# Gate and up projections as seven half-depth block products, weights by casting transfers

## The diff under test

The gate and up weights of one f, split in depth, are taken as a 2x2 block matrix (rows gate and up, columns lower and upper 1024 channels), and the input as a 2x2 block matrix (lower and upper channels, token chunk 0 and 1). Their product is formed by seven block products of 8 matmuls each in place of eight. VectorE forms four combinations of the weights for each f and four of the input for each half; sums of products are formed partly by accumulating in a PSUM bank, partly on ScalarE and VectorE. The gate, up and down weights are loaded by GpSimd's DMA queue with a cast from f32 to bf16 in the transfer. The adds and the stores of `hpass_items` and `final_items` move from GpSimd to VectorE and to SP's queue, in place in the loaded tile; these have one buffer in GATEUP and DOWN(0) in place of two. The constant HK is 8. The core of the diff (in GATEUP only the new lines; the old ones stand in the functions above):

```diff
@@ hpass_items @@
...
                 tsl = slice(q * 512, (q + 1) * 512)
-                xx, mm, hh_, qq = xh[n % 2], mh[n % 2], hst[n % 2], sqh[n % 3]
+                xx, mm, qq = xh[n % nb], mh[n % nb], sqh[n % 2]
                 kb.dma(SP, xx.ds, xx.t[:, :], xT[c * 128:(c + 1) * 128, tsl], writes=[xx.r])
                 kb.dma(SP, mm.ds, mm.t[:, :], mixs[c * 128:(c + 1) * 128, tsl], reads=[mix_res[c][q]], writes=[mm.r])
-                kb.op(DVE, "scalar_tensor_tensor", dict(out=hh_.t[:, :], in0=mm.t[:, :], scalar=gains.t[:, KC + c:KC + c + 1],
-                                                        in1=rstdm.t[:, tsl], op0=ALU.mult, op1=ALU.mult),
-                      reads=[mm.r, gains.r, rstdm.r], writes=[hh_.r])
-                kb.op(POOL, "tensor_tensor", dict(out=hh_.t[:, :], in0=hh_.t[:, :], in1=xx.t[:, :], op=ALU.add),
-                      reads=[xx.r], writes=[hh_.r])
-                kb.dma(POOL, hh_.ds, hs[c * 128:(c + 1) * 128, tsl], hh_.t[:, :], reads=[hh_.r], writes=[h_res[c][q]])
-                kb.op(ACT, "activation", dict(out=qq.t[:, :], in_=hh_.t[:, :], func=AF.Square),
-                      reads=[hh_.r], writes=[qq.r])
+                kb.op(DVE, "scalar_tensor_tensor", dict(out=mm.t[:, :], in0=mm.t[:, :], scalar=gains.t[:, KC + c:KC + c + 1],
+                                                        in1=rstdm.t[:, tc * 512:(tc + 1) * 512], op0=ALU.mult, op1=ALU.mult),
+                      reads=[gains.r, rstdm.r], writes=[mm.r])
+                kb.op(DVE, "tensor_tensor", dict(out=mm.t[:, :], in0=mm.t[:, :], in1=xx.t[:, :], op=ALU.add),
+                      reads=[xx.r], writes=[mm.r])
+                kb.dma(SP, mm.ds, hs[c * 128:(c + 1) * 128, tsl], mm.t[:, :], reads=[mm.r], writes=[h_res[c][q]])
+                kb.op(ACT, "activation", dict(out=qq.t[:, :], in_=mm.t[:, :], func=AF.Square),
+                      reads=[mm.r], writes=[qq.r])
@@ u2_items @@
...
                 kb.dma(SP, x.ds, x.t[:, :], hs[c * 128:(c + 1) * 128, tsl], reads=[h_res[c][q]], writes=[x.r])
-                kb.op(DVE, "scalar_tensor_tensor", dict(out=u2.t[:, c, tc * 512:(tc + 1) * 512], in0=x.t[:, :],
+                kb.op(DVE, "scalar_tensor_tensor", dict(out=u2.t[:, pt, k, :], in0=x.t[:, :],
                                                         scalar=gains.t[:, 2 * KC + c:2 * KC + c + 1],
-                                                        in1=rstd2.t[:, tsl], op0=ALU.mult, op1=ALU.mult),
-                      reads=[x.r, gains.r, rstd2.r], writes=[u2.r])
+                                                        in1=rstd2.t[:, tc * 512:(tc + 1) * 512], op0=ALU.mult, op1=ALU.mult),
+                      reads=[x.r, gains.r, rstd2.r], writes=[u2p[pt]])
+                if kh == 1 and tc == 1:
+                    def sub(d, i0, i1):
+                        kb.op(DVE, "tensor_tensor", dict(out=u2.t[:, d, k, :], in0=u2.t[:, i0, k, :],
+                                                         in1=u2.t[:, i1, k, :], op=ALU.subtract),
+                              reads=[u2p[i0], u2p[i1]], writes=[u2p[d]])
+                    sub(4, 3, 0)
+                    sub(5, 2, 4)
+                    sub(6, 1, 5)
+                    sub(3, 2, 3)
@@ final_items @@
...
-                hh_, ff_, oo = hl[n % nbuf], fl[n % nbuf], ot[n % nbuf]
+                hh_, ff_ = hl[n % nbuf], fl[n % nbuf]
                 kb.dma(SP, hh_.ds, hh_.t[:, :], hs[c * 128:(c + 1) * 128, tsl], reads=[h_res[c][q]], writes=[hh_.r])
                 kb.dma(SP, ff_.ds, ff_.t[:, :], ffs[c * 128:(c + 1) * 128, tsl], reads=[ff_res[c][q]], writes=[ff_.r])
-                kb.op(DVE, "scalar_tensor_tensor", dict(out=oo.t[:, :], in0=ff_.t[:, :],
+                kb.op(DVE, "scalar_tensor_tensor", dict(out=ff_.t[:, :], in0=ff_.t[:, :],
                                                         scalar=gains.t[:, 3 * KC + c:3 * KC + c + 1],
                                                         in1=rstd3.t[:, tc * 512:(tc + 1) * 512], op0=ALU.mult, op1=ALU.mult),
-                      reads=[ff_.r, gains.r, rstd3.r], writes=[oo.r])
-                kb.op(POOL, "tensor_tensor", dict(out=oo.t[:, :], in0=oo.t[:, :], in1=hh_.t[:, :], op=ALU.add),
-                      reads=[hh_.r], writes=[oo.r])
-                ev = kb.dma(POOL, oo.ds, outT[c * 128:(c + 1) * 128, tsl], oo.t[:, :], reads=[oo.r])
+                      reads=[gains.r, rstd3.r], writes=[ff_.r])
+                kb.op(DVE, "tensor_tensor", dict(out=ff_.t[:, :], in0=ff_.t[:, :], in1=hh_.t[:, :], op=ALU.add),
+                      reads=[hh_.r], writes=[ff_.r])
+                ev = kb.dma(SP, ff_.ds, outT[c * 128:(c + 1) * 128, tsl], ff_.t[:, :], reads=[ff_.r])
@@ GATEUP @@
     def GATEUP(hf, filler):
...
+        raw = [[Slot(kb, f"wr{i}_{j}", [128, KC, 128], BF16, dma=True) for j in range(2)] for i in range(3)]
+        comb = [Slot(kb, f"ws{i}", [128, HK, 128], BF16) for i in range(6)]
+        sg1 = Slot(kb, "sg1", [128, 512], F32)
+        x1s, vv, ww = x1_slots, v_slot, w_slot
+        wops = {}
+        cn = {"s": 0}
+
+        def load_w(f):
             for j, w in enumerate((wfg_t, wfu_t)):
...
+                sl = raw[f % 3][j]
+                kb.dma(POOL, sl.ds, sl.t[:, :, :], w[f], writes=[sl.r])
+
+        def comb_w(f):
+            g, u = raw[f % 3]
+            a11, a12 = g.t[:, 0:HK, :], g.t[:, HK:KC, :]
+            a21, a22 = u.t[:, 0:HK, :], u.t[:, HK:KC, :]
+            sl = []
+            for _ in range(4):
+                sl.append(comb[cn["s"] % 6])
+                cn["s"] += 1
+            s2, s3, s1, s4 = sl
+
+            def tt(dst, in0, in1, op, rd):
+                kb.op(DVE, "tensor_tensor", dict(out=dst.t[:, :, :], in0=in0, in1=in1, op=op), reads=rd, writes=[dst.r])
+            tt(s1, a21, a22, ALU.add, [u.r])
+            tt(s2, s1.t[:, :, :], a11, ALU.subtract, [s1.r, g.r])
+            tt(s3, a11, a21, ALU.subtract, [g.r, u.r])
+            tt(s4, a12, s2.t[:, :, :], ALU.subtract, [g.r, s2.r])
+            wops[f] = {1: (a11, g.r, 0), 2: (a12, g.r, 1), 3: (s4.t, s4.r, 2), 4: (a22, u.r, 6),
+                       5: (s1.t, s1.r, 4), 6: (s2.t, s2.r, 5), 7: (s3.t, s3.r, 3)}
+
+        def prod(f, p, bank, start, stop):
+            wt, wr_, part = wops[f][p]
+            bt, br_ = bank
+            kb.group(PE, [("matmul", dict(out=bt[:, :], lhsT=wt[:, k, :], rhs=u2.t[:, part, k, :],
+                                          start=(start and k == 0), stop=(stop and k == HK - 1),
+                                          skip_group_check=True)) for k in range(HK)],
+                     reads=[wr_, u2p[part]], writes=[br_])
+
+        def set_of(f):
+            return [banks[3 * (f % 2) + i] for i in range(3)]
+
+        def copy_out(dst, bank):
+            kb.op(ACT, "activation", dict(out=dst.t[:, :], in_=bank[0][:, :], func=AF.Copy), writes=[bank[1], dst.r])
+
+        def add_in(dst, bank):
+            kb.op(DVE, "tensor_tensor", dict(out=dst.t[:, :], in0=bank[0][:, :], in1=dst.t[:, :], op=ALU.add),
+                  writes=[bank[1], dst.r])
+
+        load_w(0)
+        load_w(1)
+        comb_w(0)
+        for f in range(FC + 1):
+            if f < FC:
+                Y, Z, Q = set_of(f)
+                x1 = x1s[f % 2]
+                prod(f, 1, Y, True, True)
+                copy_out(x1, Y)
+            if f > 0:
+                g = f - 1
+                Yg, Zg, Qg = set_of(g)
+                xg = x1s[g % 2]
+                prod(g, 3, Yg, False, True)
+                kb.op(ACT, "activation", dict(out=sg1.t[:, :], in_=Yg[0][:, :], func=AF.Silu),
+                      writes=[Yg[1], sg1.r])
+                kb.op(DVE, "tensor_tensor", dict(out=aT.t[:, g, 512:1024], in0=ww.t[:, :], in1=sg1.t[:, :],
+                                                 op=ALU.mult), reads=[ww.r, sg1.r], writes=[aT.r])
+            if f < FC:
+                prod(f, 2, Z, True, True)
+                add_in(x1, Z)
+                kb.op(ACT, "activation", dict(out=x1.t[:, :], in_=x1.t[:, :], func=AF.Silu), writes=[x1.r])
+            if f > 0:
+                prod(g, 4, Qg, False, True)
+                add_in(vv, Qg)
+                kb.op(DVE, "tensor_tensor", dict(out=aT.t[:, g, 0:512], in0=vv.t[:, :], in1=xg.t[:, :],
+                                                 op=ALU.mult), reads=[vv.r, xg.r], writes=[aT.r])
+                wops.pop(g)
+            if f + 2 < FC:
+                load_w(f + 2)
+            if f < FC:
+                prod(f, 6, Y, False, True)
+                copy_out(vv, Y)
+                prod(f, 7, Q, True, True)
+                if f + 1 < FC:
+                    comb_w(f + 1)
+                prod(f, 5, Y, False, True)
+                copy_out(ww, Y)
+                add_in(ww, Q)
@@ DOWN @@
...
-        wd = [Slot(kb, f"wd{i}", [128, FC, 128], BF16) for i in range(2)]
+        wd = [Slot(kb, f"wd{i}", [128, FC, 128], BF16, dma=True) for i in range(3)]
...
-        def fillD(c):
```

(144 more changed lines are left out.)

## The program it belongs to

```python
def swiglu(u, w_gate, w_up, w_down):
    return (jax.nn.silu(u @ w_gate) * (u @ w_up)) @ w_down

mix = token_mixer(rms_norm(h, norm_mix_pre[l]), w_in[l], ...)     # two attentions, gates, output projection
h = h + rms_norm(mix, norm_mix_post[l])
ff = swiglu(rms_norm(h, norm_ffn_pre[l]), w_ffn_gate[l], w_ffn_up[l], w_ffn_down[l])   # 2048 -> 5632 -> 2048
h = h + rms_norm(ff, norm_ffn_post[l])
```

## Baseline

| | us |
|---|---|
| the profiled execution's own time | 4538.76 |
| span of its slowest core in the trace | 4537.2 |
| five timed runs | 4539.75, 4542.33, 4848.24, 4897.21, 4901.78 (median 4848.24) |
| PE busy | 3857.7 (85%) |
| VectorE busy | 1964.1 (43%) |
| GpSimd busy | 606.6 (13%) |
| DMA | 756.92 MB, mean 167 GB/s |

### Its profile

The page is one execution under the profiler, slowest core; times in us unless marked ns, Lnnn a source line. Parts: engine busy times, 40 slices in busy tenths (PEclk is TensorE's granted clock), DMA queues, the critical chain, the costliest instruction groups (busy, mean ns, idle before and its releaser), DMA issues.

```text
span 4537.2 us, 53253 instructions; the slowest of 8 cores (4502.9 to 4537.2 us)
## 1 busy us (share of the span) xinstructions
PE 3857.7 (85%) x17500; PEld 1708.1 (38%) x17500; DVE 1964.1 (43%) x2142; ACT 941.4 (21%) x1421; POOL 606.6 (13%) x709
## 2 busy tenths in 40 slices
PE   2487777879895999989977599999999999999983
PEld 0233333334342444434433244444444444444431
DVE  1479888867776333123312422232222322233332
ACT  3044444433333111311123111111111000001100
POOL 0022222211111111011123001000000000000013
PEclk5688988889997999989989799999999999999996
DMA  6344444321111443654468765554765566658997
GB/s 226 134 102 103 94 110 102 95 79 50 65 45 59 170 148 122 210 182 157 147 194 247 222 191 197 192 186 170 229 202 168 192 198 193 190 188 278 313 288 234
DMA packets 345344, 756.92 MB, mean 167 GB/s; under 512 B 199152, under 2 KB 207856, under 8 KB 283632
## 3 DMA queue, kind: packets, MB, share of 16 engines
q1 hardware_dynamic: 316400, 686.38, 49.0%
q10 hardware_dynamic: 18432, 33.56, 2.2%
q0 software_dynamic: 10240, 33.56, 2.0%
HBM read 633.86 MB, written 75.50 MB: 156 GB/s over the span
## 4 chain that ended last, share of the span: by engine, by line
PE 64%; DMA 16%; DVE 10%; issue 4%; ACT 3%; POOL 2%; DVEq 0%; SPq 0%; ACTq 0%; POOLq 0%
PE ps L83 64%; DMA wstD<-wfd_t 7%; DVE Pr L83 4%; DMA hs<-hst 2%; DMA xs<-xT 2%; DVE rec L83 1%; DMA WTA<-wp 1%; ACT kap L83 1%; DVE acc L83 1%; POOL hst L83 1%; DVE wd L83 1%; DMA mh<-mixs 1%; DMA wstA<-wg_t 1%; ACT bet L83 1%; POOL bet L83 1%
## 5 line engine op out<-in xcount | busy, mean ns | idle before, releaser
L83 PE MATMUL ps<-u,wgu 128*128 128x512 bf16 x5632 | 1224.6, 380 | 50.1 <-DVE wgu L83 50.1
L83 PE MATMUL ps<-uT,wbf 128*128 128x512 bf16 x3072 | 773.4, 400 | 62.5 <-DVE qT L83 24.3
L83 PEld LDWEIGHTS ps<-u,wgu 128*128 128x128 bf16 x5632 | 551.7, 98 | 717.7 <-issue 55.8
L83 PE MATMUL ps<-aT,wd 128*128 128x512 bf16 x2816 | 635.5, 387 | 51.4 <-DVE wd L83 51.3
L83 PE MATMUL ps<-uT,wgA 128*128 128x512 bf16 x2048 | 457.6, 382 | 46.7 <-DVE wgA L83 46.7
L83 DVE TENSOR_TENSOR aT<-ps,sg 128x512 bf16<-128x512 f32 x176 | 121.8, 692 | 865.5 <-PE ps L83 865.5
L83 PEld LDWEIGHTS ps<-uT,wbf 128*128 128x128 bf16 x3072 | 309.8, 102 | 446.6 <-issue 140.7
L83 PEld LDWEIGHTS ps<-aT,wd 128*128 128x128 bf16 x2816 | 279.0, 99 | 399.8 <-issue 81.2
L83 DVE CAST wd<-wstD 128x2048 bf16<-128x2048 f32 x144 | 163.8, 1138 | 390.2 <-PE ps L83 245.8
L83 PEld LDWEIGHTS ps<-uT,wgA 128*128 128x128 bf16 x2048 | 201.5, 98 | 292.9 <-issue 54.7
L83 ACT ACTIVATE sg<-ps 128x512 f32<-128x512 f32 x176 | 105.1, 597 | 900.0 <-PE ps L83 881.0
(11 more groups left out here) (86 smaller groups left out, 2773.0 us busy)
## 6 DMA issues: line engine op xcount, KB each, us to landing
wstD<-wfd_t SPq DMA_DIRECT2D x96, 1024.0 KB, 8.4
wstC<-wfg_t SPq DMA_DIRECT2D x88, 1024.0 KB, 9.7
wstC<-wfu_t SPq DMA_DIRECT2D x88, 1024.0 KB, 5.9
wstA<-wg_t SPq DMA_DIRECT2D x64, 1024.0 KB, 5.9
wst<-wqkv_t SPq DMA_DIRECT2D x48, 1024.0 KB, 5.7
wstD<-wfd_t SPq DMA_DIRECT2D x48, 768.0 KB, 9.7
xs<-xT SPq DMA_DIRECT2D x32, 1024.0 KB, 6.1
wstA<-wb_t SPq DMA_DIRECT2D x32, 1024.0 KB, 4.9
```

The costliest lines, as they stand in the source:

```text
L83: ins = getattr(eng, meth)(**kw)
```

## Measured

The edit cost 2.0% of the run time.

The changed kernel is slower: 1.020 times the time of the kernel before (95% interval 1.014 to 1.025), 4616 to 4667 us, 4631 in the mean, against 4541 us.

A forecast was written before the change was run, and what follows sets the result against it. The prediction took the gate and up stages as bound by the matmuls on PE. Its sum was 4538 - 152 - 10 + 50 + 35 + 15 - 15, about 4460 us, range 4370 to 4570.

The forecast's parts named there:

- The matmuls: Gate and up stages: 352 fewer matmuls in each, 704 x 0.216 = 152 us less, all on the path.
- VectorE's new work: Gate and up stages: about 9 us of combining and adding per f against 12.1 us of matmuls; PE stays the limit.
- The tail: After the last down matmul: 60 us for 16 items before, about 6 us an item after, 35 us more.
- The second output projection: Pass forming h there: store on SP waits for VectorE before the next load; 8 us an item, 50 us more.
- The small terms: Dropped casts save perhaps 10 us where stages meet; extra subtractions before the first product cost about 15 us.
- The casting loads: Last down projection, 369 us at 306 GB/s: casting in the transfer reads the same bytes; only 15 us less.
- the feared way: Casting transfers at half of 306 GB/s: last stage about 600 us, kernel about 4800 us; chance of slower 0.13.

## Afterwards

### Why the prediction was wrong

Forecast were 4460 us (4370 to 4570) and a gain of 78 us; measured were 4631 us in the mean against 4541, a ratio of 1.020 (1.014 to 1.025), which leaves open whether the loss is above or below 2%. The main cause: the output stores were put on SP's DMA queue ahead of the next item's loads (an item is one 128x512 tile of an element-wise pass), so that SP stands at each store until VectorE has done the item, and no load is issued ahead. With only that order changed, each store issued one item later on the same queue, the kernel took 4430 us, 0.973 (0.970 to 0.977) times the kernel before. The order alone thus costs about 200 us, more than the seven products bring. The prediction named this wait and put it at 50 us in the second output projection and 35 us in the tail; these stages grew by 89 and 153 us.

- **The matmuls: right.** Forecast were 704 matmuls of 0.216 us less, 152 us, all on the path. On core 5 the two GATEUP stages fell by 64 and 74 us, 138 in all; in the first of them PE stood idle for 10 us. In GATEUP(1) PE is busy for 609.46 us of 609.5 before and 534.58 of 535.5 after, a ratio of 0.877 for 7/8 of the matmuls. VectorE's new work did not bind: 308 us busy in that stage, 7.0 us for each f, where the prediction had 9.
- **The tail: the step that failed.** The tail is the time after the last down matmul. The prediction took its 60 us for 16 items and put the new order at "about 6 us an item, 35 us more". The tail grew by 153 us, from 63.5 to 216.8: 26 items at 8.3 us. The mechanism was the one named (store on SP, no prefetch), but both factors were too small.
  - The price: an item is a load of 5.7 us, 1.4 us of VectorE, and about 1 us until SP has issued the store and the two loads, which the prediction left out; its lower figure for the load, 4 us, stands in no row. With the store one item later the price fell to 4.5 us.
  - The count: the same pass also runs as a filler beside the second half of the last down projection, and the prediction took its sixteen items there as done. The 256 KB loads land 18.6 to 21.9 us after issue there while DMA is at 0.99, an item takes 14 to 41 us, six of sixteen were done, and ten came on top in the tail. With the forecast 16 items, the price of 8.3 us would have given 133.
  - The order is not the cause of the ten: with only the order mended, eight were still left over (24 items in the tail, 108 us). None was left over in the kernel before, where the down weights shared SP's queue with this pass, nor with the stores issued by GpSimd, where they shared that queue with its stores. Where the weights had a queue without this pass, they did not wait for it and it fell behind. That this is the cause is read from these runs and was not tested alone.
- **The second output projection: right mechanism, too small.** Forecast were 8 us an item, 255 us in all and 50 us more. It took 269.4 us, 8.4 an item, from 180.4: 89 us more. That the item's price was nearly right is luck: the terms named for it, a load of 7.9 us and two VectorE operations of 0.8, add up to 9.5, and in the changed kernel the load landed in 5.4 us, while the time for issuing was left out. The time before was set too high, because the 204 us window on core 1 began and ended outside the stage's matmuls (191 us there, 180 on core 5). With the store one item later the stage took 195 us on the core read.
- **The small terms.** Forecast were 10 us less where stages meet, from the dropped casts, and 15 us more for the subtractions before the first product, 5 us more in sum. On core 5 the gaps between the stages grew from 75.8 to 85.7 us, 10 in sum, nearly all of it before the first GATEUP (54.3 to 63.8).
- **The casting loads: the feared way did not come.** The stated way to slower was that casting transfers run at half of 306 GB/s, with each gate and up stage at 600 us instead of 545 (by the prediction's own terms 548 and 526). They do not: within the 320 us of the last down projection the software queue, which carries only these loads, wrote 44.70 MB of bf16, so 89.4 MB were read as f32, 279 GB/s; before, weight loads of 87.3 MB were issued in 361.6 us, 241 GB/s. The Trainium skill, page "DMA: Bandwidth & Descriptors", section "SWDGE vs HWDGE vs iDMA", states that a cast in a transfer can only be issued by GpSimd; all 224 casting loads here are on GpSimd's queue.
- **But the 41 us that the last down projection gained are no gain.** They are transfers put off into the tail. Stage and tail together took 361.6 + 63.5 = 425 us before, 320.3 + 216.8 = 537 in the changed kernel, 352.2 + 73.8 = 426 with the stores issued by GpSimd, and 320.8 + 108.3 = 429 with the store one item later. With the order mended the end of the kernel costs what it did, at a DMA share of 0.99: the casts taken off VectorE brought nothing measurable there. So the gain of 0.973 is that of the two GATEUP stages, less some 15 us that the second output projection still takes longer (195 against 180 us, on different cores; a load there still waits for the store of its buffer, 119 us in sum).
- **Where the stores stood before is no cure here.** Issued by GpSimd as before, with all else as changed, the kernel took 0.989 (0.984 to 0.994) times the kernel before: the second output projection and the tail were well (201 and 74 us), but the weights load from the same queue. In the last down projection, 352 us in place of 320, they are issued right behind a store that waits for VectorE. GATEUP took 576 and 566 us in place of 553 and 536: there a store stands behind weight loads, the next load of the pass comes late, and VectorE stands at it (91.7 us in GATEUP(1), 1.6 in the changed kernel). The GATEUP part is read from the trace and was not tested alone.
- **Neither the in-place tile nor the adds on VectorE** caused the loss by themselves: with a tile of its own for the result and the store left in its place the kernel took 1.021 (1.018 to 1.025) times the kernel before, and the two runs without the loss in these stages kept the adds on VectorE. What a tile of its own would bring together with the later store was not run.

### What to carry to other kernels

A DMA queue that issues both loads and stores is a program in order: a store that waits for an engine holds every load behind it (SP waited 220 us for VectorE in one stage, 20 with the loads first), and more buffers do not help: the tail had three, and a tile of its own for the result changed nothing. Issue the next loads first; the wait of a load for the store of its buffer comes next. When work moves to another queue, walk through its program in each stage where the pass runs, the fillers too, with the landing times of that stage, and ask how much is left over at the end. Two streams in one queue keep pace with each other; in two queues the one that nothing waits for can fall behind, as the pass that forms the output did here beside the weights; that step is read from the runs, not tested alone. A stage that gets shorter because its filler fell behind has gained nothing; add up the stage and what follows it.

### What the runs showed of the hardware

- A casting transfer is counted at the size that it writes. The software queue moved 161.50 MB, which is 176 loads of 512 KB and 48 of 1408 KB, bf16; HBM reads are the same before and after (633.86 MB on both pages). The last down projection so shows 181 GB/s where 308 stood, while it read weights faster.
- Small transfers on other queues suffered beside these loads. The DMA issues in the last down projection of the changed kernel, core 5, against 5.7 us for the same load in the tail (count, KB each, median us to landing):

```profile
wd<-wfd_t POOLq DMA_DIRECT2D x30, 1408.0 KB, 17.3
ffs<-ffst ACTq DMA_DIRECT2D x31, 256.0 KB, 16.6
fl<-ffs SPq DMA_DIRECT2D x7, 256.0 KB, 18.6
```

  The Trainium skill, page "DMA: Bandwidth & Descriptors", section "Queues, rings and completion order", states that each DMA engine takes the queues that have work in turn, a packet at a time. No run here shows the turns themselves. In the same stage of the kernel before, with f32 weight loads of 768 and 1024 KB on SP's queue and DMA at 0.95, the stores on ACT's queue took 7.9 us in place of 16.6, and the loads on SP's queue, among the weights, 14.4 in place of 18.6.
- VectorE took 0.69 us for a tensor_tensor of 1024 bf16 elements in SBUF (weights) and 0.69 us for one of 512 f32 elements, so the four weight combinations cost 2.8 us for each f.
